# First loads on two DMA queues, feed-forward loops written out, and transposes without a reader on TensorE

**Trace summary.** The page is one execution under the profiler, slowest core; times in us unless marked ns, Lnnn a source line. Parts: engine busy times, 40 slices in busy tenths (PEclk is TensorE's granted clock), DMA queues, the critical chain, the costliest instruction groups (busy, mean ns, idle before and its releaser), DMA issues.

```text
span 1730.9 us, 23501 instructions
## 1 busy us (share of the span) xinstructions
PE 1701.4 (98%) x8685; PEld 1416.6 (82%) x8685; DVE 1101.9 (64%) x1397; ACT 922.7 (53%) x1224; POOL 15.7 (1%) x72
## 2 busy tenths in 40 slices
PE   7999999999999999999999999999999999999996
PEld 6887887788887888788888888888888888888785
DVE  5667866875668756687685555655565655556564
ACT  6566646655565555654546544444444444444453
POOL 3000000000000000000000000000000000000000
PEclk9999999999999999999999999999999999999998
DMA  6665555555655556555666566666666666656553
GB/s 216 201 179 172 172 178 166 169 180 176 187 173 173 179 174 188 175 170 173 181 191 204 181 195 185 194 189 192 186 192 190 194 185 194 187 190 186 177 185 109
DMA packets 162716, 315.34 MB, mean 182 GB/s; under 512 B 10097, under 2 KB 10418, under 8 KB 162482
## 3 DMA queue, kind: packets, MB, share of 16 engines
q1 hardware_dynamic: 161584, 312.01, 59.1%
q10 hardware_dynamic: 1026, 1.87, 0.3%
HBM read 311.74 MB, written 2.10 MB: 181 GB/s over the span
## 4 chain that ended last, share of the span: by engine, by line
PE 96%; ACT 1%; DVE 1%; DMA 0%; issue 0%; SPq 0%; DVEq 0%; ACTq 0%
PE acc L665 22%; PE acc L666 22%; PE acc L671 22%; PE acc L679 6%; PE turn L679 6%; PE turn L685 3%; PE acc L685 3%; PE turn L671 3%; PE turn L666 3%; PE turn L665 3%; PE turn L707 2%; PE turn L734 0%; PE turn L758 0%; PE turn L805 0%; PE turn L746 0%; DMA w_raw<-in_w_in_dram 0%
## 5 line engine op out<-in xcount | busy, mean ns | idle before, releaser
L1282 DVE TENSOR_TENSOR w_lo<-w_raw,w_hi 128x1024 fp32r<-128x1024 f32 x588 | 719.8, 1224 | 569.9 <-ACT w_hi L943 567.3
L943 ACT ACTIVATE w_hi<-w_raw 128x1024 fp32r<-128x1024 f32 x588 | 622.6, 1059 | 713.0 <-PE acc L671 457.9
L665 PE MATMUL acc<-w_hi,hT 128*128 128x512 f32 x1120 | 442.5, 395 | 6.9 <-DVE hT L1322 4.7
L666 PE MATMUL acc<-w_hi,hT 128*128 128x512 f32 x1120 | 437.3, 390 | 0.0
L671 PE MATMUL acc<-w_lo,hT 128*128 128x512 f32 x1120 | 300.1, 390 | 0.0
L665 PEld LDWEIGHTS acc<-w_hi,hT 128*128 128x128 f32 x1120 | 210.8, 188 | 52.3 <-ACT w_hi L943 5.9
L671 PEld LDWEIGHTS acc<-w_lo,hT 128*128 128x128 f32 x1120 | 210.7, 188 | 44.3
L666 PEld LDWEIGHTS acc<-w_hi,hT 128*128 128x128 f32 x1120 | 211.0, 188 | 42.3
L665 PE MATMUL acc<-w_hi,mT_hi 128*128 128x512 f32 x416 | 164.5, 395 | 0.0
L666 PE MATMUL acc<-w_hi,mT_lo 128*128 128x512 f32 x416 | 162.2, 390 | 0.0
L679 PE MATMUL acc<-hT,w_hi 128*128 128x512 f32 x448 | 140.2, 394 | 0.8 <-issue 0.8
(11 more groups left out here) (231 smaller groups left out, 1520.0 us busy)
## 6 DMA issues: line engine op xcount, KB each, us to landing
w_raw<-in_w_in_dram SPq DMA_DIRECT2D x232, 512.0 KB, 3.7
w_raw<-in_w_up_dram SPq DMA_DIRECT2D x128, 512.0 KB, 3.7
w_raw<-in_w_down_dram SPq DMA_DIRECT2D x128, 512.0 KB, 4.7
w_raw<-in_w_out_dram SPq DMA_DIRECT2D x64, 512.0 KB, 3.8
w_raw<-in_w_ple_gate_dram SPq DMA_DIRECT2D x32, 512.0 KB, 3.9
x_sb<-in_x_dram SPq DMA_DIRECT2D x8, 256.0 KB, 7.7
w_raw<-in_w_ple_proj_dram SPq DMA_DIRECT2D x4, 512.0 KB, 4.3
out_dram<-x_sb SPq DMA_DIRECT2D x3, 512.0 KB, 4.6
```

The costliest lines, as they stand in the source:

```text
L665: pe.matmul(a, hi[:, k, t, :], w_hi[:, s, kk, :], start=first and kk == 0, stop=False)
L666: pe.matmul(a, lo[:, k, t, :], w_hi[:, s, kk, :], start=False, stop=False)
L943: act.activation(w_hi[:, n % W_SLOTS], w_raw[:, n % RAW_SLOTS], ACT.Copy)\
L1282: dve.tensor_tensor(w_lo[:, n % W_SLOTS], w_raw[:, n % RAW_SLOTS], w_hi[:, n % W_SLOTS].bitcast(F32), ALU.subtract).then_inc(w_lo_ready, 1)
```

**Old kernel.**

| what | us |
|---|---|
| time, median of 3 runs | 1731.58 |
| the profiled execution: its own time / its span | 1732.77 / 1730.9 |
| TensorE matmul busy | 1701.4 (98%) |
| TensorE weight load busy | 1416.6 (82%) |
| VectorE busy | 1101.9 (64%) |
| ScalarE busy | 922.7 (53%) |
| first chunk's matmuls start / end (chain of waits) | 12.82 / 17.86 |
| HBM traffic | 315.34 MB, mean 182 GB/s |

**Computes.**

```
def reference(x, p, positions, g_mix, w_in, ...):            # x: 1 x 256 x 2048, all float32
    h = rmsnorm(x, g_mix[i])
    z = h @ w_in[i]
    q_r, f_r, i_r, og_r, q_a, k_a, v_a, gate_a, gate_b = split_columns(z)
    ...                                                       # recurrence o_a, attention o_b
    merged = concatenate([sigmoid(gate_a) * o_a, sigmoid(gate_b) * o_b], axis=-1)
    x = x + merged @ w_out[i]
    h = rmsnorm(x, g_mlp[i])
    x = x + square(relu(h @ w_up[i])) @ w_down[i]
    x = x + sigmoid(x @ w_ple_gate[i]) * (p[i] @ w_ple_proj[i])
    return rmsnorm(x, g_final)
```

**Change tried.** ScalarE's DMA queue issues g_mix, then the first weights, then g_mlp; SyncE's queue begins with x. g_mix is transposed alone, ahead of the first part of x; the other small rows are transposed before chunk 1 and copied to cols by VectorE after that chunk's w_lo. In chunk 0 ScalarE writes one high half of hT before w_hi, VectorE both low halves before w_lo, and TensorE takes its products one half of the rows after the other, each as soon as its half of hT is there. TensorE runs eight transposes that nobody reads at the start, and eight more just before chunk 0. The sines of the rotary tables are taken three steps later. The loop over three rounds becomes straight code on four engines.

```diff
@@ -216,6 +216,7 @@
 
         x_landed = [[sem(f"x_landed{t}{cb}") for cb in range(4)] for t in range(TT)]
         rows_filled = sem("rows_filled")
+        g_mix_landed = sem("g_mix_landed")
         rows_landed = sem("rows_landed")
         sinks_landed = sem("sinks_landed")
         pos_landed = sem("pos_landed")
@@ -404,7 +405,8 @@
             read_by[name] = (signal, value)
             jobs[bank].append(name)
 
-        use(("rows",), 3, cols_ready, 1)
+        use(("g_mix",), 3, cols_ready, 1)
+        use(("rows",), 3, cols_ready, 2)
         for cb in range(4):
             for t in range(TT):
                 use(("xT", cb, t), t + 2 * (cb % 2), tmp_full, 2 * cb + t + 1)
@@ -518,8 +520,6 @@
 
         @block.sync
         def _(sp):
-            sp.dma_start(rows[0:16, :], g_mix[0].rearrange("(h p) -> h p", p=P)).then_inc(rows_landed, 16)
-            sp.dma_start(rows[16:32, :], g_mlp[0].rearrange("(h p) -> h p", p=P)).then_inc(rows_landed, 16)
 
             def load_x(cb):
                 cs = slice(cb * COLS, (cb + 1) * COLS)
@@ -560,10 +560,11 @@
                 sp.dma_start(w_raw[:, n % RAW_SLOTS], src).then_inc(w_landed[n % RAW_SLOTS], 16)
 
             for slot in HEAD:
-                load(slot)
+                if slot[0]:
+                    load(slot)
                 if slot[0] in (1, 2, 3):
                     load_x(slot[0])
-            with sp.Fori(0, ROUNDS) as r:
+            for r in range(ROUNDS):
                 for slot in BODY:
                     load(slot, r)
             for slot in TAIL:
@@ -656,7 +657,15 @@
                 if turned(kind, j):
                     turned_chunk(n, col, c, s, first, last, r)
                     return
-                for kk in range(2):
+                if n == 0:
+                    for t in range(TT):
+                        pe.wait_ge(hi_done, t + 1)
+                        for kk in range(2):
+                            pe.matmul(acc_of(kind, j, col, t)[:], hi[:, kk, t, :], w_hi[:, s, kk, :], start=kk == 0, stop=False)
+                        pe.wait_ge(hT_ready, t + 1)
+                        for kk in range(2):
+                            pe.matmul(acc_of(kind, j, col, t)[:], lo[:, kk, t, :], w_hi[:, s, kk, :], start=False, stop=False)
+                for kk in range(2 if n else 0):
                     k = 2 * c + kk
                     for t in range(TT):
                         if kind == "kv" and c % 2 == 0 and kk == 0:
@@ -875,22 +884,34 @@
                         turn(("uT", j, col, t), lambda i: u_sb[:, col, t, i * P:(i + 1) * P])
 
 
+            def idle_turns(n):
+                for _ in range(n):
+                    pe.transpose(acc[1][1][:, 0:P], ident[:], ident[:])
+
             pe.wait_ge(ident_made, 1)
-            pe.wait_ge(rows_landed, 16 * 4)
-            pe.transpose(bank(("rows",))[:, 0:P], rows[:], ident[:]).then_inc(full(("rows",)), 1)
+            idle_turns(8)
+            pe.wait_ge(g_mix_landed, 16)
+            pe.transpose(bank(("g_mix",))[:, 0:16], rows[0:16, :], ident[0:16, 0:16]).then_inc(full(("g_mix",)), 1)
             for slot in HEAD:
                 n = slot[0]
 
+                if n == 1:
+                    pe.wait_ge(rows_landed, 16 * 3)
+                    signal, value = bank_free(("rows",))
+                    pe.wait_ge(signal, value)
+                    pe.transpose(bank(("rows",))[:, 0:P], rows[:], ident[:]).then_inc(full(("rows",)), 1)
                 for cb in range(4):
                     if n == (0, 1, 2, 4)[cb]:
                         for t in range(TT):
                             pe.wait_ge(x_landed[t][cb], 16)
                             x_turn("xT", cb, t)
+                if n == 0:
+                    idle_turns(8)
                 chunk(slot)
                 steps(n)
                 if n >= UP0:
                     up_turn(slot)
-            with pe.Fori(0, ROUNDS) as r:
+            for r in range(ROUNDS):
                 for slot in BODY:
                     chunk(slot, r)
             for slot in TAIL:
@@ -916,6 +937,10 @@
         @block.scalar
         def _(act):
             chain = Chain(act, "act_chain")
+            act.dma_start(rows[0:16, :], g_mix[0].rearrange("(h p) -> h p", p=P)).then_inc(g_mix_landed, 16)
+            first_w = w_in[0].rearrange("(k p) n -> p k n", p=P)[:, 0:2, KV0:KV0 + COLS]
+            act.dma_start(w_raw[:, 0], first_w).then_inc(w_landed[0], 16)
+            act.dma_start(rows[16:32, :], g_mlp[0].rearrange("(h p) -> h p", p=P)).then_inc(rows_landed, 16)
             act.dma_start(rows[32:64, :], lb_logits.rearrange("a (h p) -> (a h) p", p=P)).then_inc(rows_landed, 16)
 
             act.wait_ge(rows_filled, 1)
@@ -1002,7 +1027,7 @@
                 for t in range(TT):
                     if n == t + 3:
                         sum_squares(t, 0, za[:].rearrange("p a b -> p (a b)"))
-                if n == 2:
+                if n == 5:
                     rope_sines()
                 if n == 5:
                     rsqrt_start(0, V, Y, TT)
@@ -1237,9 +1262,11 @@
                             act.wait_ge(ss_ready, 8 + 2 * cb + t + 1)
 
             for slot in HEAD:
+                if slot[0] == 0:
+                    x_hi(0, 0, 0)
                 split_hi(slot)
                 if slot[0] in (0, 2, 4, 6):
-                    for t in range(TT):
+                    for t in range(1 if slot[0] == 0 else 0, TT):
                         x_hi(0, slot[0] // 2, t)
 
                 act.wait_ge(w_hi_ready, slot[0] + 1)
@@ -1248,7 +1275,7 @@
                     steps(n)
                 if n >= UP0:
                     mlp_steps(HEAD[n])
-            with act.Fori(0, ROUNDS) as r:
+            for r in range(ROUNDS):
                 for i, slot in enumerate(BODY):
                     split_hi(slot, r)
                     if i >= LAG:
@@ -1668,15 +1695,22 @@
                 for t in range(TT):
                     add_scaled(x_sb[:, t, 3 * COLS:4 * COLS], acc_of("down", 2, 3, t)[:], t)
 
-            dve.wait_ge(full(("rows",)), nth(("rows",)))
-            dve.tensor_copy(cols[:], bank(("rows",))[:, 0:P]).then_inc(cols_ready, 1)
+            dve.wait_ge(full(("g_mix",)), nth(("g_mix",)))
+            dve.tensor_copy(cols[:, 0:16], bank(("g_mix",))[:, 0:16]).then_inc(cols_ready, 1)
             dve.wait_ge(cols_ready, 1)
             for slot in HEAD:
                 if slot[0] in (0, 2, 4, 6):
                     for t in range(TT):
                         x_weighted(0, slot[0] // 2, t)
+                if slot[0] == 0:
+                    for t in range(TT):
+                        x_lo(0, 0, t)
                 split_lo(slot)
-                if slot[0] in (0, 2, 4, 6):
+                if slot[0] == 1:
+                    dve.wait_ge(full(("rows",)), nth(("rows",)))
+                    dve.tensor_copy(cols[:, 16:P], bank(("rows",))[:, 16:P]).then_inc(cols_ready, 1)
+                    dve.wait_ge(cols_ready, 2)
+                if slot[0] in (2, 4, 6):
                     for t in range(TT):
                         x_lo(0, slot[0] // 2, t)
 
@@ -1686,7 +1720,7 @@
                     steps(n)
                 if n > UP0:
                     mlp_steps(HEAD[n])
-            with dve.Fori(0, ROUNDS) as r:
+            for r in range(ROUNDS):
                 for i, slot in enumerate(BODY):
                     split_lo(slot, r)
                     if i >= LAG:
```

**Estimate beforehand.** TensorE, busy for 98% of the span, was taken to bound the kernel. The terms 5.0 - 0.3 + 0.8 = 5.5 us, a little less as the queues share DMA engines, gave 1726.3 us, range 1724.6 to 1728.7.

**Outcome.** The edit hardly moved the run time (-0.29%).

| | before | after |
|---|---|---|
| time, median of 11 runs each, us | 1731.67 (1730.62 to 1732.87) | 1727.02 (1726.60 to 1727.81) |
| ratio, 95% interval | | 0.9971 [0.9963, 0.9979] |
| span of the profiled execution, us | 1730.9 | 1725.3 |
| TensorE matmul busy, us | 1701.4 | 1703.4 |

The medians are 4.65 us apart, the two spans 5.6 us: the profiled execution of before took 1732.77 us, 1.1 us above its median.

The account below looks back on a forecast made before the run.

Parts of the forecast that it names:

- TensorE bounds it, so the start's gain stays: Whole span: TensorE is busy for 98% of it, nearly without gaps, so time gained at the start stays to the end.
- The weights would land near 8 us: At the start: weights and x, each issued about a microsecond or more earlier, move side by side; weights land near 8 us.
- The products would begin at 9.4 us: Chunk 0: second transpose of x, ending at 8.08 us before, ends 0.9 us earlier; eight idle transposes of 0.28 us follow.
- w_lo would end chunk 0's chain: Chunk 0: w_hi, hT's halves, then w_lo are done at 11.6 us; chunk 0 ends near 12.9 us, between 12.5 and 14.1.
- The idle transposes, which nobody reads, bring TensorE's fast pace earlier: Chunk 0, whose products ran at half speed: fast pace comes earlier; gain of 5.0 us, or 3.8 at the slow pace.
- 0.3 us back for the small rows: Before chunk 1: the later copy of the small rows holds a bank of its transpose and gives back some 0.3 us.
- Two back-edges for 0.8 us: Between rounds: writing them out removes two back-edges, where TensorE waited 0.8 us for nothing else.
- No new fetch stalls from straight code: Written-out rounds: HEAD's straight code ran without such gaps, so no new ones were expected.
- The forecast's way to slower: Written-out rounds: fetching holds TensorE 0.4 us at each of 36 blocks, costing 14 us, time 1741; slower by over 0.2%: 0.02.
- start term: Start to the end of chunk 0: a gain of 5.0 us from chunk 0 ending near 12.9 us instead of 17.86.
- rounds term: Rounds written out: a gain of 0.8 us from the two removed back-edges.

**Why the forecast of the time held, and where its steps missed.**

The time was 1727.02 us against 1731.67 before, ratio 0.9971 [0.9963, 0.9979]; 1726.3 us had been forecast, in a range of 1724.6 to 1728.7. The main cause is the start: TensorE bounds the kernel, and in the two traces its products of the second chunk of weights (chunk 1) begin 4.33 us earlier (14.41 against 18.74 us) and are still 4.27 us earlier at 900 us. With the change but the loop put back, which leaves the start alone, the kernel took 1728.57 us, 3.7 us below before on the same chip (1732.23 us). Counted by the moment at which ScalarE begins the first w_hi (the weights rounded), 2.11 of the 4.33 us lie ahead of it (7.52 against 9.63 us) and 2.22 behind it (6.89 against 9.11 us from there to chunk 1).

- **TensorE bounds it, so the start's gain stays: right.** Of the 4.33 us, 4.27 were left at 900 us, and the time without the written-out rounds had ratio 0.9982 [0.9973, 0.9991].
- **The weights would land near 8 us: right as a time, not shown as to its means.** They were to be issued a microsecond or more earlier, on a queue of their own, and to move beside x. They were issued at 1.26 us in place of 2.66 and were there at 7.52 us. But with the first weights issued behind x on SyncE's queue, at 1.71 us, they were there at 7.25 us, and the kernel took 1726.61 us, so the second queue is not needed for it. The earlier issue, with no small rows ahead of x and the weights on that queue, is 0.95 us of it; why they come earlier by more than that is open. The amount is uncertain: in three traces with the old loads w_hi started at 9.63, 9.10 and 8.41 us, in three with the new ones at 7.52, 7.90 and 7.43 us, 1.4 us apart on average.
- **The products would begin at 9.4 us: right by luck.** The sum had the second transpose of x end 0.9 us earlier, at 7.18 us, and the eight idle transposes behind it take 0.28 us each. It ended at 7.67 us in place of 8.08, only 0.4 us earlier, and the idle ones took 1.71 us together, 0.21 us each. The two errors cancel, and the first product came at 9.37 us. In all three traces with the weights on a queue of their own the second transpose of x waited for its data until 6.46 to 6.78 us; with the weights behind x it could follow the first without a hole, at about 5.5 us. The reading is that x shares the DMA engines with the weights of the other queue. The Trainium skill, DMA: Bandwidth & Descriptors, section "Queues, rings and completion order", says that each DMA engine takes turns between the queues that have work for it; these traces agree, with 6.55 us against about 5.5.
- **w_lo would end chunk 0's chain: missed, and this is the step that failed.** The sum had w_lo, the remainder of the first weights, ready at 11.6 us and chunk 0 ending 1.29 us later, at 12.9. w_lo was ready at about 11.0 us, but its products began only at 12.30: TensorE was still at its eight w_hi products, which took 2.93 us, most of them 0.43 us each, and the four w_lo products then took 0.92 us. What set the end was TensorE's own slow pace. Chunk 0 ended at 13.22 us, 4.64 us earlier than before, where 5.0 was forecast (3.8 at the slow pace).
- **The new order inside chunk 0** was in the sum but not priced by itself. Put alone into the kernel before, it gave 1729.84 us (ratio 0.9987 [0.9977, 0.9996]), about 2.1 us, the largest single part that was measured. The products wait for one half of the activations (hT) and for w_hi only, no longer for both halves with w_lo ahead of them on VectorE. The new loads were not tried without the new order.
- **The idle transposes, which nobody reads, bring TensorE's fast pace earlier: right, and small.** Without them the products start 0.83 us earlier, chunk 0 ends 0.68 us later, and the kernel took 1727.81 us.
- **0.3 us back for the small rows (norm weights and the like), transposed and copied later: right.** From the end of chunk 0 to chunk 1's products it takes 1.19 us, against 0.87 us (0.88 by the chain) for the transposes alone before.
- **Two back-edges for 0.8 us: right in kind, too small in this pair, and the size is not a constant.** A back-edge is the jump from the end of a round of the loop to its beginning. TensorE's idle time there is 0.82 us in the trace of before, but 1.16 us is lost from start to start, and the trace gains 1.37 us over the rounds. With the loop and the new start the gaps were 0.48 and 0.20 us, and with the loop and only the new order of chunk 0 they were 0.28 and 0.41 us (start to start, 1.20 and 1.33 us in place of 0.92). With the loads of the positions and the sinks issued later, they were zero. The rounds written out alone gave 1730.86 us, ratio 0.9994 [0.9985, 1.0003], which the times do not tell from no change.
- **No new fetch stalls from straight code: right.** TensorE has no wait on "issue", idle time that nothing in the profile explains, in any trace with the rounds written out. The forecast's way to slower, a hold of 0.4 us at each of 36 blocks of code and so 14 us, did not come.

The terms of the traces sum to 5.6 us, the medians to 4.65. The 5.5 us of the forecast meet the 5.6 of the traces because a start term that was 0.4 us too large and a rounds term that was 0.6 us too small cancel; that part is luck. Against the medians the forecast, lowered to 5.3 us, came out 0.65 us too large. The likeliest reason is that it took its terms from one execution, which was itself 1.1 us above the median.

**What to carry to other kernels.**

When one engine is busy for 98% of the span, look at what it waits for before its first product, and let it begin on the smallest part of its operands that is ready; here the order of three engines' first few instructions was worth about 2.1 us by itself, of 3.7 us for the whole start. Before a load gets a queue of its own, ask what it will slow down: here the weights came no earlier for it, and the part of x that had to come first came a microsecond later, though the time was the same (1727.02 and 1726.61 us). A term that is read from one trace and is smaller than a microsecond should be taken from several executions if they are to be had.

**What the runs showed of the hardware.**

TensorE's pace changes at the start, in the kernel before near the end of chunk 0. At first a product of 512 columns takes 0.43 us, which is 1.2 columns a nanosecond and fits the 1.2 GHz level; later it takes 0.23 us, 2.2 columns a nanosecond, near the 2.4 GHz level. Two lines of its chain of waits:

```profile
14.44 0.43 PE acc L666
18.97 0.23 PE acc L666
```

The granted clock is no help, as the stretches of the kernel before show (from, to, length; busy us and count of PE, PEld, DVE, ACT, POOL; granted clock, DMA share, GB/s):

```profile
12.50:17.00 4.50, 4.18 (x10) 3.35 (x11) 2.07 (x3) 1.23 (x2) 3.82 (x8) 1.00 1.05 391
17.00:20.00 3.00, 3.00 (x19) 2.50 (x18) 1.60 (x3) 0.88 (x2) 2.23 (x7) 1.00 0.57 210
```

It reads 1.00 in both. Two kernels with the same start did not change pace at the same place. In the kernel before, the four w_lo products took 1.29 us; with only the rounds written out they took 1.71 us and the transposes behind them 1.21 in place of 0.87 us. So weights which came 0.5 us earlier saved nothing (chunk 0 ended at 17.82 and 17.86 us). The Trainium skill, TensorE: Matmul & The Clock Gate, section "What's actually happening", says that the throttled state is the default and activity releases it. The traces agree: with the eight idle transposes in front, the pace changed during the w_hi products, and without them only during the w_lo products.

The gap at a back-edge of a loop need not fall on the engine that bounds the kernel. It was 0.51 and 0.65 us on TensorE before. It was nothing on TensorE, and 6.00 and 5.95 us on ScalarE, when two DMA issues and the sines had moved in ScalarE's code. Why it moves was not tried.
